# First q units from x before the norm, the sample's work in the T stage, four kv units behind q_0 and q_1

**Trace summary.** One profiled execution on the slowest core, in us unless ns is written; L12 is line 12 of the kernel. 1 busy time (PEld: TensorE's weight loads), 2 busy tenths in 40 slices (PEclk: granted clock), 3 DMA queues, 4 the chain that ended last, 5 costly groups with the idle time before them and its releaser, 6 DMA issues.

```text
span 470.9 us, 9300 instructions; the slowest of 8 cores (463.5 to 470.9 us)
## 1 busy us (share of the span) xinstructions
PE 432.8 (92%) x3446; PEld 419.2 (89%) x3446; DVE 193.9 (41%) x365; ACT 116.8 (25%) x224; POOL 80.4 (17%) x76
## 2 busy tenths in 40 slices
PE   0589998999899898999999999998999999999994
PEld 0579988988898898998999999998999999999993
DVE  2923896359964716475210813221182222100003
ACT  3203512436544342566311100000420000000001
POOL 0364251010000000415000320383141000000000
PEclk9999999999999979998999999889999999999998
DMA  7897665756473237498422789748858888989971
GB/s 223 259 280 262 235 201 169 229 187 200 123 276 102 111 93 222 139 244 253 178 89 91 225 288 297 264 157 262 287 194 295 300 293 290 297 280 303 288 259 45
DMA packets 31026, 103.47 MB, mean 220 GB/s; under 512 B 5896, under 2 KB 6024, under 8 KB 30472
## 3 DMA queue, kind: packets, MB, share of 16 engines
q1 hardware_dynamic: 30696, 101.84, 66.5%
q10 hardware_dynamic: 288, 1.05, 0.6%
HBM read 100.05 MB, written 2.83 MB: 218 GB/s over the span
## 4 chain that ended last, share of the span: by engine, by line
PE 78%; DVE 7%; DMA 5%; SPq 3%; issue 3%; ACT 3%; POOL 0%; DVEq 0%; ACTq 0%; POOLq 0%
PE psum L614 39%; PE psum L861 12%; DMA slab_raw<-w_stream 5%; PE psum L604 4%; PE psum L742 2%; PE psum L743 2%; PE psum L744 2%; PE psum L701 2%; PE psum L784 2%; PE psum L783 2%; PE psum L785 2%; PE psum L605 2%; DVE slab_lo L1075 1%; PE psum L818 1%; SPq L415 1%
## 5 line engine op out<-in xcount | busy, mean ns | idle before, releaser
L614 PEld LDWEIGHTS psum<-hn,slab_raw 128*128 128x128 f32 x704 | 85.8, 202 | 7.8 <-issue 7.7
L614 PE MATMUL psum<-hn,slab_raw 128*128 128x130 f32 x704 | 87.0, 287 | 6.1 <-DVE hn L1195 4.2
L614 PEld LDWEIGHTS psum<-x_g,slab_raw 128*128 128x128 f32 x512 | 57.5, 190 | 0.5 <-issue 0.5
L614 PE MATMUL psum<-x_g,slab_raw 128*128 128x130 f32 x512 | 57.6, 274 | 0.0
L861 PE MATMUL psum<-f,slab_raw 128*128 128x130 f32 x512 | 57.5, 274 | 0.0
L861 PEld LDWEIGHTS psum<-f,slab_raw 128*128 128x128 f32 x512 | 57.4, 190 | 0.0
L1075 DVE TENSOR_TENSOR slab_lo<-slab_raw,slab_hi 128x1024 fp32r<-128x1024 f32 x24 | 36.7, 1534 | 10.7 <-ACT slab_hi L883 5.6
L742 PE MATMUL psum<-key_hl,slab_hi 128*128 128x256 f32 (+6 forms) x88 | 28.2, 321 | 3.4 <-DVE slab_lo L1075 2.2
L883 ACT ACTIVATE slab_hi<-slab_raw 128x1024 fp32r<-128x1024 f32 x24 | 25.4, 1059 | 13.1 <-DMA slab_raw<-w_stream 11.5
L743 PE MATMUL psum<-key_hl,slab_hi 128*128 128x256 f32 (+6 forms) x88 | 27.9, 317 | 0.0
L744 PE MATMUL psum<-key_hl,slab_lo 128*128 128x256 f32 (+6 forms) x88 | 27.6, 314 | 0.0
(11 more groups left out here) (296 smaller groups left out, 714.3 us busy)
## 6 DMA issues: line engine op xcount, KB each, us to landing
slab_raw<-w_stream SPq DMA_DIRECT2D x176, 512.0 KB, 4.7
xm<-x_halo SPq DMA_DIRECT2D x4, 256.0 KB, 5.8
mem<-mem SPq DMA_DIRECT2D x1, 1024.0 KB, 10.4
o_kv<-kv_t SPq DMA_DIRECT2D x1, 1024.0 KB
state_t<-state_t SPq DMA_DIRECT2D x1, 1024.0 KB, 5.2
slab_raw<-w_own SPq DMA_DIRECT2D x2, 512.0 KB, 4.6
o_C_s<-state_t SPq DMA_DIRECT2D x1, 1024.0 KB
gv_raw<-gv SPq DMA_DIRECT2D x1, 552.0 KB, 12.8
```

The costliest lines, as they stand in the source:

```text
L614: last = pe.matmul(bank(u, e)[:, 0:width], b["slab_raw"][:, n % RING, P * c:P * c + P], moving(k), start=k == 0, stop=k == blocks - 1)
```

**Timings so far.**

| | before |
|---|---|
| timed runs | 475.7 and 497.66 us, median 486.68 |
| profiled execution, time | 472.39 us |
| profiled execution, span | 470.9 us, slowest of 8 cores (463.5 to 470.9) |
| TensorE busy | 432.8 us, 92% |
| VectorE, ScalarE, GpSimd busy | 193.9, 116.8, 80.4 us |
| granted TensorE clock, mean of the cores | 0.971 to 0.982 |
| moved | 103.47 MB, mean 220 GB/s |

**Reference program.**

```python
h = rmsnorm(x, g_pre_mix)          # x / sqrt(mean(x*x) + eps) * g
proj = h @ w_in                    # pool channels | q k v o | gates | xq | branch gates
kv = rmsnorm(mem, g_mem) @ w_mem_kv                 # 256 memory tokens
y_pool = pool_mix(u, ...)          # causal means over 2, 4, 8, 16 tokens, minus the token
hm, C, n, m = mlstm(q, k, v, ig, lf, C0, n0, m0)    # 4 heads of 256
y_x = memory_attention(xq, mk, mv)                  # sample: with its own cached mk, mv
merged = sum_b sigmoid(gate_b) * (y_b @ w_br_b)
x = x + rmsnorm(merged @ w_out)
x = x + rmsnorm(square(relu(rmsnorm(x) @ w_ff1)) @ w_ff2)
```

**Patch.** q_0 and q_1 multiply x times its gain, and VectorE multiplies their sums by the norm's reciprocal as it takes them. The own tokens come in one transfer and the halo in another, later, with a norm of its own (unit nh). The memory tokens are split without their norm, and the kv sums are scaled by it afterwards; their squares are added on GpSimd down to two blocks ahead of the matmul with ones. The four kv units move ahead of q_2, constants and rows are loaded later, the pooled means go behind q_2 to xq_1, and the sample's units (dg, ds, db, dt, do) later, the last four into the T stage. Some sums of squares and key sums on VectorE are cut or moved, and branch gates 3 to 6 are put through the sigmoid with the later ones.

```diff
@@ -33,8 +33,8 @@
 
 RING = 7
 HI_RING = 5
-AHEAD = {"kv": 4, "X": 2, "T": 4}
-LOW_AHEAD = {"kv": 3, "X": 2, "T": 3}
+AHEAD = {"kv": 3, "X": 2, "T": 4}
+LOW_AHEAD = {"kv": 2, "X": 2, "T": 3}
 SLOTS = 4
 
 V_PRE, V_MEM, V_POST, V_MLP, V_FF, V_POOL = 0, 8, 16, 24, 32, 40
@@ -45,18 +45,20 @@
 
 
 def unit_order():
-    units = [("no",), ("q", 0), ("q", 1), ("nm",), ("q", 2), ("q", 3), ("dg",), ("xq", 0), ("xq", 1)]
-    units += [("kv", i) for i in range(4)]
-    units += [("g", 0), ("vt",), ("g", 1), ("xs",), ("g", 2), ("u", 0), ("xt",), ("u", 1), ("xo",)]
+    units = [("no",), ("q", 0), ("q", 1), ("kv", 0), ("nm",), ("kv", 1), ("kv", 2), ("nh",), ("kv", 3), ("q", 2), ("q", 3)]
+    units += [("xq", 0), ("xq", 1), ("g", 0), ("vt",), ("g", 1), ("xs",), ("g", 2), ("dg",), ("u", 0), ("xt",), ("u", 1), ("xo",)]
     small = {1: [("yp", 0), ("yp", 1)]}
     for i in range(8):
         units += [("k", i // 2, i % 2, 0), ("k", i // 2, i % 2, 1)] + small.get(i, [])
-    sample = {3: [("ds",)], 4: [("db",)], 5: [("dt",)], 6: [("do",), ("ts",)]}
-    for i in range(BLOCKS):
-        units += [("X", i)] + sample.get(i, [])
+    for i in range(BLOCKS - 1):
+        units += [("X", i)]
+    units += [("ts",), ("X", BLOCKS - 1)]
     units += [("g", 3), ("tr",), ("g", 4), ("g", 5), ("ac",), ("g", 6), ("bc",)]
     units += [("g", 7), ("g", 8), ("g", 9), ("g", 10), ("g", 11)]
-    units += [("T", i) for i in range(KD)] + [("den",), ("dn",)]
+    sample = {2: [("ds",)], 3: [("db",)], 4: [("dt",)], 5: [("do",)]}
+    for i in range(KD):
+        units += [("T", i)] + sample.get(i, [])
+    units += [("den",), ("dn",)]
     units += [("o", 0), ("o", 1), ("o", 2), ("o", 3), ("p", 0), ("x", 0), ("p", 1), ("x", 1)]
     units += [("v", i) for i in range(HEADS)] + [("p", 2), ("x", 2), ("p", 3), ("cq",), ("x", 3)]
     units += [("m", 0), ("m", 1), ("m", 2), ("m", 3)]
...
@@ -116,9 +118,11 @@
 HIGH_AFTER = {("g", 7): (0, 1), ("g", 8): (1, 3), ("g", 9): (3, 6), ("g", 10): (6, 8)}
 SCORE_AFTER = {("bc",): (0, 1), ("g", 7): (1, 3), ("g", 8): (3, 6), ("g", 9): (6, 8)}
 LOW_AFTER = {("g", 8): (0, 1), ("g", 9): (1, 3), ("g", 10): (3, 6), ("g", 11): (6, 8)}
-RAW_GATES = (("g", 7), ("g", 8), ("g", 9), ("g", 10), ("g", 11))
-
-POOL_AFTER = {("kv", 0): 0, ("kv", 1): 1, ("kv", 2): 2, ("kv", 3): 3}
+RAW_GATES = tuple(("g", i) for i in range(3, 12))
+
+POOL_AFTER = {("q", 2): 0, ("q", 3): 1, ("xq", 0): 2, ("xq", 1): 3}
+
+KEYS_AFTER = {("k", 3, 1, 1): (4, 5)}
 
 STREAM_NO = []
 for _n in range(SLABS):
...
@@ -403,44 +409,43 @@
                 src = d["w_own"][n - SLAB_FIRST[SLAB_UNIT[n]]] if name[0] == "C" else d["w_stream"][STREAM_NO[n]]
                 sp.dma_start(b["slab_raw"][:, n % RING, :], src).then_inc(s_slab[n % RING], 16)
 
-            for k in range(4):
-                sp.dma_start(b["xm"][:, 2 * k:2 * k + 2, :], d["x_halo"][:, 2 * k:2 * k + 2, :]).then_inc(s_x[k], 16)
-                if k == 0:
-                    sp.dma_start(b["xd"][:, :, :], d["x_dec"]).then_inc(s_xd, 16)
-                    sp.dma_start(b["vec"][:, :], d["vecs"]).then_inc(s_vec, 16)
+            sp.dma_start(b["vec"][:, :], d["vecs"]).then_inc(s_vec, 16)
+            sp.dma_start(b["x_own"][:, :, :], d["x_own"]).then_inc(s_x_own, 16)
             slab(0)
             slab(1)
-            sp.dma_start(b["mem"][:, :, :], d["mem"]).then_inc(s_mem, 16)
-            for name in ("bif", "bias", "m0", "n0", "diag_mask", "inv0", "own_hot", "wp_raw"):
-                sp.dma_start(whole(b[name]), d[name]).then_inc(s_const, 16)
-            sp.dma_start(b["pool_buf"][:, :, 0:15], d["pool_buf"]).then_inc(s_const, 16)
-            slab(2)
-            slab(3)
-            sp.dma_start(b["gv_raw"][:, :, :], d["gv"]).then_inc(s_own, 16)
-            sp.dma_start(b["h_row"][:, :], d["x_row"].to_broadcast([P, D])).then_inc(s_rows, 16)
-            sp.dma_start(b["g_row"][:, :], d["g_row"].to_broadcast([P, D])).then_inc(s_rows, 16)
-            for n in range(4, SLABS):
+            for e in range(2):
+                sp.dma_start(b["mem"][:, 4 * e:4 * e + 4, :], d["mem"][:, 4 * e:4 * e + 4, :]).then_inc(s_mem[e], 16)
+            for n in (4, 2, 3, 5, 6):
+                slab(n)
+            sp.dma_start(b["x_halo"][:, :, :], d["x_halo"]).then_inc(s_halo, 16)
+            for n in range(RING, SLABS):
                 name = UNITS[SLAB_UNIT[n]]
                 first = n == SLAB_FIRST[SLAB_UNIT[n]]
+                if first and name == ("kv", 2):
+                    sp.dma_start(b["gv_raw"][:, :, :], d["gv"]).then_inc(s_own, 16)
+                    for const in ("bif", "bias", "m0", "n0", "diag_mask", "inv0", "own_hot", "wp_raw"):
...
+                        sp.dma_start(whole(b[const]), d[const]).then_inc(s_const, 16)
+                    sp.dma_start(b["pool_buf"][:, :, 0:15], d["pool_buf"]).then_inc(s_const, 16)
+                if first and name == ("xq", 0):
+                    sp.dma_start(b["h_row"][:, :], d["x_row"].to_broadcast([P, D])).then_inc(s_rows, 16)
+                    sp.dma_start(b["g_row"][:, :], d["g_row"].to_broadcast([P, D])).then_inc(s_rows, 16)
                 if first and name == ("g", 3):
-                    for i in range(4):
-                        sp.wait_ge(*summed(("kv", i)))
+                    sp.wait_ge(s_kv, 4)
                     sp.dma_start(d["o_kv"], b["kv_t"][:, :, :]).then_inc(s_stored, 16)
                 if first and name == ("T", KD - 1):
 
...
+            def add_squares(t, ready, sem_):
+
+                pool.wait_ge(*ready)
+                pool.tensor_tensor(t[:, 0:4, :], t[:, 0:4, :], t[:, 4:8, :], ALU.add).then_inc(sem_, 1)
+                pool.wait_ge(sem_, 1)
+                pool.tensor_tensor(t[:, 0:2, :], t[:, 0:2, :], t[:, 2:4, :], ALU.add).then_inc(sem_, 1)
             def edge(g):
 
                 pool.wait_ge(s_pool_f, g + 1)
...
+            add_squares(b["mem_sq"], (s_mem_sq, 2), s_mem_sum)
+            add_squares(b["halo_sq"], (s_halo_sq, 1), s_halo_sum)
             for u, name in enumerate(UNITS):
                 kind = name[0]
+                if name == ("kv", 2):
+                    pool.wait_ge(s_hnm, 2)
+                    window(0)
+                    window(1)
+                    pool.wait_ge(s_own, 16)
+                    pool.tensor_tensor(b["gv_g"][:, :, :], b["gv_raw"][:, :, :], b["vec"][:, V_PRE:V_PRE + KD].unsqueeze(2).to_broadcast([P, KD, GV]),
+                                       ALU.mult).then_inc(s_gv_g, 1)
                 if name in POOL_AFTER:
                     g = POOL_AFTER[name]
                     if g + 2 < 4:
                         window(g + 2)
                     edge(g)
-                if kind == "q":
-                    if name[1] == 3:
-
-                        pool.wait_ge(s_own, 16)
-                        pool.tensor_tensor(b["gv_g"][:, :, :], b["gv_raw"][:, :, :], b["vec"][:, V_PRE:V_PRE + KD].unsqueeze(2).to_broadcast([P, KD, GV]),
-                                           ALU.mult).then_inc(s_gv_g, 1)
-                elif kind == "nm":
-                    pool.wait_ge(s_mem_r, 1)
-                    pool.wait_ge(s_mem_g, 1)
-                    pool.tensor_tensor(b["mem"][:, :, :], b["mem"][:, :, :], b["mem_r"][:, :].unsqueeze(1).to_broadcast([P, KD, MEM]), ALU.mult)\
-                        .then_inc(s_mem_h, 1)
...
 
                     pe.wait_ge(s_free[u % SLOTS], u // SLOTS)
                 if kind == "no":
-                    pe.wait_ge(s_sq_sum, 1)
-                    pe.matmul(bank(u, 0)[:, 0:258], b["ones"][:, :], b["sq_own"][:, 0, :], start=True, stop=True).then_inc(s_pe, 1)
-                elif kind == "nm":
                     for k in range(KD):
-                        pe.wait_ge(s_mem_sq, k // 4 + 1)
-                        last = pe.matmul(bank(u, 0)[:, 0:MEM], b["ones"][:, :], b["mem_sq"][:, k, :], start=k == 0, stop=k == KD - 1)
-                    last.then_inc(s_pe, 1)
+                        pe.wait_ge(s_x_sq, k // 4 + 1)
+                        last = pe.matmul(bank(u, 0)[:, 0:N], b["ones"][:, :], b["sq_own"][:, k, :], start=k == 0, stop=k == KD - 1)
+                    last.then_inc(s_pe, 1)
+                elif kind in ("nm", "nh"):
+                    squares, ready, width = (b["mem_sq"], s_mem_sum, MEM) if kind == "nm" else (b["halo_sq"], s_halo_sum, P)
+                    pe.wait_ge(ready, 2)
+                    for k in range(2):
+                        last = pe.matmul(bank(u, 0)[:, 0:width], b["ones"][:, :], squares[:, k, :], start=k == 0, stop=k == 1)
+                    last.then_inc(s_pe, 1)
+                elif kind == "q" and name[1] < 2:
+                    for e in range(2):
+                        full_tile(u, e, n + e, lambda k: b["x_g"][:, k, :], ready=lambda k: (s_x_g, k // 4 + 1)).then_inc(s_pe, 1)
                 elif kind in ("q", "xq", "g", "o"):
-                    pe.wait_ge(s_hn_row, 3)
+                    pe.wait_ge(s_hn_row, 2)
                     for e in range(2):
```

(174 more changed lines are left out.)

88 lines of the change are left out of this document (38 added, 50 removed).

**Outcome.** Run time went down by 2.6%.

The changed kernel is faster. The median of its runs is 462.05 us (458.17 at the fastest) against 473.32 us before, which is 11.3 us less. In many executions some cores are granted a lower clock and take longer; the ratio of the two kernels leaves these executions out, and is 0.974, 95% interval 0.970 to 0.979, which is about 12 us. The forecast was 463 us.

A forecast was written before the change was run, and what follows sets the result against it. The prediction took TensorE as the bound, 432.8 of 470.9 us busy. Terms 6.2 + 1 + 2.2 + 1.5 + 1 = 11.9 us came off about 474 us, giving 462, and 463 with a little given back; range 456 to 472.

The forecast's parts named there:

- The start: Start of the kernel: q_0 needs only x times its gain and begins near 11.5 us, not 17.8; 6.2 us won.
- The queue: Loads early on: the third q unit's 2.0 us slab wait goes, q_1 may wait about 1 us; net 1 us.
- The memory norm: Memory norm's matmuls, 3.62 us, shrink to a quarter and the halo norm adds some 0.5; net 2.2 us won.
- The splits at kv: kv units: the 2.1 us wait for slab_lo goes, as pooled sums move behind q and xq units; 1.5 us won.
- the way to lose: kv units behind q_1 want slabs and parts too early, sample's chain stalls the T stage: some 8 us back, 471 us.
- The first X unit: Before the first X unit: spread key sums and a cheaper reduction shorten the 2.2 us wait; 1 us won.
- The sample's units: Small matmuls move from X to T stage: same work, the 0.83 clock behind them may follow; nothing counted.

**Why the forecast of 463 us came true, and which of its steps did not.**

The forecast of 463 us met 462.05 us, and the direction was right. The sum behind it was not: 11.9 us were expected ahead of the X stage and nothing from the sample's work, and the traces show 7.0 us ahead of it and 2.5 us from the sample's work, with about 2 us in the g units, which the sum did not name. Two errors of opposite sign met, and that the time came out is luck.

- **The start, put at 6.2 us, which "should come off the end".** (17.8 less 11.5 is 6.3.) q_0 does begin 4.6 us earlier (17.8 to 13.2 us, median of the cores). x was put at 7 us and landed at 7.6 (10.3 on the slowest core), with a table load of 1.3 us between it and the squares; the norm's matmuls were put from 8.6 to 11.5 and ran from 9.7 to 13.2. But the earlier start by itself is worth nothing: with q_0 and q_1 put back on normed x, q_0 began 3.0 us later and the X stage at 112.0 us and not 111.9. This is the step that failed: idle time at the start was priced as if nothing behind it waited for anything else. Two things do. On five cores kv_0 waits 3.2 to 4.5 us for low parts, which VectorE makes late. On three cores kv_2 waits 4.0 to 4.9 us for slab 8, which ScalarE has at 32.0 us in either case; ScalarE and VectorE then need 7 us more, in program order, until its low part is there at 39. With the start put back, TensorE was idle for 2.0 us from q_0 to the end of the kv units, and not for 5.1.
- **The queue, put at 1 us.** Loading constants and rows later, alone in the kernel before, took 1.9 us off the front by the medians (2.1 +- 1.8 by the means, counted from q_0), and the slab waits of 0.2 to 3.4 us on six cores with it. The change also moved gv and the constants right in front of slab 8, and on five cores q_1 now waits 0.8 to 2.0 us for its slab; about 1 us was put for that.
- **The memory norm, put at 2.2 us.** It shrank from 3.62 to 1.03 us, with 0.61 for the halo's, so by 2.0 us. With its full sum put back, the X stage began at 112.1 us: worth nothing, because the wait for slab 8 takes it up.
- **The splits at kv, put at 1.5 us won.** The wait of 2.1 us became one of 3.2 to 4.9 us, at kv_0 or kv_2. This was named as the way to lose, and it takes what the start and the norm give.
- **The first X unit, put at 1 us.** It waits 2.4 us, 2.2 before. With the key sums and the reduction put back, the X stage took as long (41.4 us).
- **The sample's units, "the same work", nothing counted.** The matmuls are the same, 6.1 us; what surrounds them is not. In the X stage they cost waits of 1.3 us and a stretch at a granted clock of 0.71 (10 us on the core shown), in the T stage less. With these units moved alone in the kernel before, its cores took 2.9 us less (+- 1.7); with them put back into the changed kernel, 3.1 us more by the medians, and 5 where the cores just under the limit of the clock are counted in.

The main cause of the measured 12 us is therefore in two parts. The front is 7.0 us shorter, 5.9 of them idle time of TensorE that is gone (24.5 to 18.6 us, mean of the cores). The sample's move gives about 3 us (2.5 by the stage lengths, 2.9 alone, 3.1 or more undone). About 2 us more are in the g units, where six of eight cores have no stretch at half clock any more; what brought that about was not tested. Of the front, the late constants give about 2 us alone, barely clear of the scatter of the cores (2.1 +- 1.8). How the other 5 us divide among the later halo, the smaller norms and the order of units isn't settled: the start and the norm put back singly are absorbed, so that they have no prices of their own, and with the kv units put behind xq_1 the pooled means came too late and held TensorE for 10.4 us, so that this run tells nothing of the order. What limits the front now is shown in part: with GpSimd's sum of the squares moved away from VectorE's low parts, the wait at kv_0 fell, and all eight cores waited at kv_2 for slab 8, for 2.5 to 5.9 us.

As to the clock, the Trainium skill, "TensorE: Matmul & The Clock Gate", Part 1, says that the throttled state is the default and that activity releases it. The traces agree: the low stretches (0.71 before, 0.60 with the sample's units put back) stand behind the sample's small matmuls and waits, and with those units moved away, in the kernel before alone, the X stage is at 1.00 on the core shown.

**What to carry to other kernels.**

Before idle time at the start is counted as won, look for the next thing that doesn't move with it: here another engine's splits, and the landing of a slab a few units later with the in-order work of two engines behind it. When several engines feed one, put back each part singly and read where a late unit begins: here three edits worth 2 to 3 us at the start moved it by 0.1 to 0.9 us, one of them the wrong way, and none beyond the scatter of the cores. Small, dependent matmuls cost more here than their own time: price the clock behind them, and try them in another stage.

**What the runs showed of the hardware.**

- One VectorE operation with two SBUF inputs (128x256) took 2579 ns where its seven neighbours took 480 ns, while GpSimd added two halves of the squares, 128x1024 each (2.4 to 2.7 us on the five cores where this happened). With GpSimd's sum moved away all eight took 476 to 481 ns. The Trainium skill, "GPSIMD Engine Reference", section 1, has the SBUF interfaces shared with VectorE, with contention for instructions with two SBUF inputs; the trace agrees. Two such low-part operations of 128x1024 took 1.97 and 1.98 us in place of 1.22 on a core where they fell beside GpSimd, whose operation took 3.7 us there.
- A 520 KB transfer that only one of 22 KB was issued ahead of, at 1.5 us, landed at 6.3 to 10.3 us over the eight cores of one execution, 7.6 in the median.
- ScalarE loaded its table for 1.28 us only once x had landed, ahead of the first square, on each core.
